# An encoder's expert stream in the first layer: five single transfers at its begin, memory jobs one pair earlier, memory weights in contiguous blocks

## The edit

Three things. The list of the first layer's stream begins with more single transfers: matrices 8, 9, 10, 11, 14 and 15 are single (before: 8 and 9), and then the slot pairs take turns in the order (4, 5), (0, 1), (6, 7). The memory jobs 1 to 5 stand in pairs 2 to 6, and the second and third memory load stand ahead of matrices 20 and 32 in the stream (before: 26 and 38). `ca_wkv` is laid out on the host so that a load reads one contiguous run per partition: blocks of 256 columns, in each the eight rows of the partition. The matmuls read it in that layout; those of the values, which multiply 512 columns at once, take two blocks with a stride between them.

```diff
-KV_PAIR = 3
+KV_PAIR = 2

-STREAM0, LAST0 = expert_stream(((KEPT,), (HALVES,), (4, 5), (6, 7), (0, 1), (HALVES,), (4,)), ((6, 7), (0, 1), (4, 5)),
-                               ((4, (0, 2)), (26, (1, 2)), (38, (2, 2))))
+STREAM0, LAST0 = expert_stream(((KEPT,), (HALVES,), (4, 5), (6, 7), (0, 1), (HALVES,), (4,), (5,), (6,), (0, 1), (7,), (HALVES,)),
+                               ((4, 5), (0, 1), (6, 7)), ((4, (0, 2)), (20, (1, 2)), (32, (2, 2))))

-    wkv_v = a["ca_wkv"].rearrange("l (p k) n -> l p k n", k=NK)
     def kv_load(sp, layer, s, c0, n):
-        sp.dma_start(slot(s)[:, 0:NK * n].rearrange("p (k n) -> p k n", k=NK),
-                     wkv_v[bass.ds(layer, 1), :, :, c0:c0 + n].rearrange("l p k n -> p (l k) n")
-                     ).then_inc(landed[s], 16)
+        sp.dma_start(slot(s)[:, 0:NK * n], a["ca_wkv"][layer, :, NK * c0:NK * (c0 + n)]).then_inc(landed[s], 16)
+
+    def kv_weights(s, n):
+        return slot(s)[:, 0:NK * n].rearrange("p (c k n) -> p k c n", k=NK, n=T)

     def kv_next_keys(pe, n, b, ks):
-        w, c0 = kv_next_w(pe, n), ((2 * n + b) % 4) * P
+        w = kv_next_w(pe, n)
         for k in ks:
-            ins = pe.matmul(ps[:, KV_BANK[n], b * T:(b + 1) * T], w[:, k, c0:c0 + P], memT1[:, k, :],
+            ins = pe.matmul(ps[:, KV_BANK[n], b * T:(b + 1) * T], w[:, k, n % 2, b * P:(b + 1) * P], memT1[:, k, :],
                             start=(k == 0), stop=(k == NK - 1))

     def kv_next_values(pe, n):
         w = kv_next_w(pe, n)
         for k in range(NK):
-            ins = pe.matmul(ps[:, KV_BANK[n], :], memT1[:, k, (n % 2) * P:(n % 2 + 1) * P], w[:, k, :],
+            ins = pe.matmul(ps[:, KV_BANK[n], :].rearrange("p (c n) -> p c n", c=2),
+                            memT1[:, k, (n % 2) * P:(n % 2 + 1) * P], w[:, k, :, :],
                             start=(k == 0), stop=(k == NK - 1))

+def column_blocks(w):
+    l, d, n = w.shape
+    w = w.reshape(l, P, NK, n // T, T).transpose(0, 1, 3, 2, 4)
+    return np.ascontiguousarray(w).reshape(l, P, NK * n)
...
+    arrays["in_ca_wkv"] = column_blocks(arrays["in_ca_wkv"])
```

More of the change, by code:

```diff
@@ L1429, in unit, with unit_kv @@
             return ring[:, MIX_SLOT[layer][u], :]
+        def unit_kv(u):
+            unit(u)
+            return kv_weights(MIX_SLOT[layer][u], 512)
         if layer == 0:
@@ L1436, in attention_pe @@
                     norm_pe(pe, 2, xn, 4)
-                w = unit(9 + n // 2).rearrange("p (k n) -> p k n", k=NK)
+                w = unit_kv(9 + n // 2)
                 for b in range(2):
-                    c0 = ((2 * n + b) % 4) * P
                     for k in range(NK):
-                        ins = pe.matmul(ps[:, n, b * T:(b + 1) * T], w[:, k, c0:c0 + P], memT[:, k, :],
+                        ins = pe.matmul(ps[:, n, b * T:(b + 1) * T], w[:, k, n % 2, b * P:(b + 1) * P], memT[:, k, :],
                                         start=(k == 0), stop=(k == NK - 1))
@@ L1445, in attention_pe @@
             for n in range(4, 8):
-                w = unit(9 + n // 2).rearrange("p (k n) -> p k n", k=NK)
+                w = unit_kv(9 + n // 2)
                 pe.wait_ge(*past("kv_evac" if n % 2 == 0 else "kv_evac_vec", n // 2 - 1))
                 for k in range(NK):
-                    ins = pe.matmul(ps[:, n % 4, :], memT[:, k, (n % 2) * P:(n % 2 + 1) * P], w[:, k, :],
+                    ins = pe.matmul(ps[:, n % 4, :].rearrange("p (c n) -> p c n", c=2),
+                                    memT[:, k, (n % 2) * P:(n % 2 + 1) * P], w[:, k, :, :],
                                     start=(k == 0), stop=(k == NK - 1))
@@ L1866, in kv_next_w @@
         pe.wait_ge(*there((0, "mem" if part == 4 else "kv", part)))
-        s = SLOT[0][("kv", part)] if part < 3 else KV_SLOT[part]
-        cols = KV_COLS[part][1]
-        return slot(s)[:, 0:NK * cols].rearrange("p (k n) -> p k n", k=NK)
+        return kv_weights(SLOT[0][("kv", part)] if part < 3 else KV_SLOT[part], KV_COLS[part][1])
     def kv_next_keys(pe, n, b, ks):
-        w, c0 = kv_next_w(pe, n), ((2 * n + b) % 4) * P
+        w = kv_next_w(pe, n)
         for k in ks:
-            ins = pe.matmul(ps[:, KV_BANK[n], b * T:(b + 1) * T], w[:, k, c0:c0 + P], memT1[:, k, :],
+            ins = pe.matmul(ps[:, KV_BANK[n], b * T:(b + 1) * T], w[:, k, n % 2, b * P:(b + 1) * P], memT1[:, k, :],
                             start=(k == 0), stop=(k == NK - 1))
@@ L1889, in kv_next_half @@
         for k in range(NK):
-            ins = pe.matmul(ps[:, KV_BANK[n], tt * T:(tt + 1) * T], m[:, k, tt * P:(tt + 1) * P], w[:, k, :],
+            ins = pe.matmul(ps[:, KV_BANK[n], tt * T:(tt + 1) * T], m[:, k, tt * P:(tt + 1) * P], w[:, k, 0, :],
                             start=(k == 0), stop=(k == NK - 1))
```

## The computation

```python
for l in range(DEPTH):                                   # DEPTH = 2
    h = h + hybrid_mixer(rms_norm(h, g_mix[l]), w_in[l], w_out[l], ...)
    h = h + memory_cross_attention(rms_norm(h, g_ca[l]), rms_norm(mem, g_mem[l]), ca_wq[l], ca_wkv[l], ca_wo[l])
    h = h + hierarchical_moe(rms_norm(h, g_moe[l]), ..., moe_w1[l], moe_w3[l], moe_w2[l])
return rms_norm(h, g_final)

def memory_cross_attention(xn, mn, wq, wkv, wo):         # wkv: 1024 x 2048; 4 heads, 256 memory tokens
    q = (xn @ wq).reshape(b, s, CA_HEADS, CA_HEAD_DIM)
    k, v = jnp.split(mn @ wkv, 2, axis=-1)
    ...
    return o @ wo

def expert_block(args):                                  # 32 experts, top 2 of one group of 8 for a token
    xblk, eid = args
    hid = jax.nn.silu(xblk @ w1[eid]) * (xblk @ w3[eid]) # w1, w3: 1024 x 512
    return hid @ w2[eid]                                 # w2: 512 x 1024
```

## The kernel as it stood

| what | value |
|---|---|
| median of three runs | 1485.91 us (1484.22 to 1489.33) |
| profiled execution | 1488.05 us, span 1486.1 us |
| PE busy | 1225.5 us (82%) |
| DVE busy | 425.7 us (29%) |
| ACT busy | 296.2 us (20%) |
| moved by DMA | 484.93 MB, mean 326 GB/s |
| share of DMA in the chain that ended last | 32% (ring<-in_moe_w 25%, arena<-in_moe_w 7%) |
| loads of memory weights, 2048 KB each | seven, median 12.2 us from issue to landing |

### One profiled run, no edit

One profiled execution on the slowest core, in us unless ns is written; L12 is line 12 of the kernel. 1 busy time (PEld: TensorE's weight loads), 2 busy tenths in 40 slices (PEclk: granted clock), 3 DMA queues, 4 the chain that ended last, 5 costly groups with the idle time before them and its releaser, 6 DMA issues.

```text
span 1486.1 us, 21431 instructions
## 1 busy us (share of the span) xinstructions
PE 1225.5 (82%) x9416; PEld 823.1 (55%) x9416; DVE 425.7 (29%) x977; ACT 296.2 (20%) x669; POOL 35.3 (2%) x43
## 2 busy tenths in 40 slices
PE   8999999997778786675789999998967757667766
PEld 7786758574546444443448785766644334434433
DVE  3776102242021121220214684125202212122122
ACT  3464102210101111100113551222101100100012
POOL 0210000000000000000000400000000000000000
PEclk9999999998989899988999999998989889888798
DMA  9434665359999999999996242862999999999996
GB/s 321 161 113 142 237 228 186 146 222 430 428 417 419 429 395 430 429 434 428 432 375 224 98 150 77 332 285 119 406 425 434 430 431 427 432 430 433 428 431 260
DMA packets 61195, 484.93 MB, mean 326 GB/s; under 512 B 13748, under 2 KB 20140, under 8 KB 46892
## 3 DMA queue, kind: packets, MB, share of 16 engines
q1 hardware_dynamic: 60812, 482.99, 79.4%
q10 hardware_dynamic: 288, 0.52, 0.1%
HBM read 481.41 MB, written 2.10 MB: 325 GB/s over the span
## 4 chain that ended last, share of the span: by engine, by line
DMA 32%; PE 26%; DVE 2%; ACT 2%; issue 1%; DVEq 0%; ACTq 0%
DMA ring<-in_moe_w 25%; PE ps L1615 8%; DMA arena<-in_moe_w 7%; PE ps L1105 4%; PE ps L2061 2%; PE ps L1468 2%; PE ps L1267 2%; PE ps L1523 2%; PE ps L1633 2%; PE ps L2074 1%; PE ps L1116 1%; PE ps L1890 0%; PE ps L1495 0%; PE ps L1821 0%; PE ps L1476 0%
## 5 line engine op out<-in xcount | busy, mean ns | idle before, releaser
L1615 PE MATMUL ps<-ring,xnT 128*32 128x256 f32 x3456 | 278.9, 476 | 192.1 <-DMA ring<-in_moe_w 183.8
L1615 PEld LDWEIGHTS ps<-ring,xnT 128*32 128x32 f32 x3456 | 147.2, 132 | 318.5 <-issue 154.3
L1105 PE MATMUL ps<-xnT,ring 128*128 128x256 f32 (+1 forms) x768 | 170.5, 381 | 2.0 <-DMA ring<-in_w_in 1.6
L1105 PEld LDWEIGHTS ps<-xnT,ring 128*128 128x128 f32 (+1 forms) x768 | 141.1, 186 | 28.9 <-issue 7.1
L1974 DVE SCALAR_TENSOR_TENSOR arena<-arena,ps 128x256 f32<-128x256 f32 x32 | 13.5, 421 | 481.6 <-ACT arena L1920 481.6
L1920 ACT ACTIVATE arena<-ps 128x256 f32<-128x256 f32 x32 | 12.3, 384 | 571.7 <-PE ps L1615 571.7
L1633 PEld LDWEIGHTS ps<-arena,xn 128*128 128x128 f32 x448 | 109.3, 335 | 10.3 <-issue 10.0
L1633 PE MATMUL ps<-arena,xn 128*128 128x128 f32 x448 | 113.2, 406 | 0.0
L1987 DVE COPY arena<-ps 32x256 f32<-32x256 f32 x128 | 54.1, 423 | 179.3 <-PE ps L2061 178.5
L2061 PE MATMUL ps<-arena 128*32 128x256 f32 x1280 | 74.7, 385 | 14.4 <-ACT arena L1929 7.6
L2061 PEld LDWEIGHTS ps<-arena 128*32 128x32 f32 x1280 | 42.0, 111 | 41.3 <-ACT arena L1929 11.4
(11 more groups left out here) (289 smaller groups left out, 1238.8 us busy)
## 6 DMA issues: line engine op xcount, KB each, us to landing
ring<-in_moe_w SPq DMA_DIRECT2D x61, 4096.0 KB, 26.1
arena<-in_moe_w SPq DMA_DIRECT2D x27, 4096.0 KB, 25.3
ring<-in_w_in SPq DMA_DIRECT2D x10, 2048.0 KB, 8.8
ring<-in_moe_w SPq DMA_DIRECT2D x10, 2048.0 KB, 13.7
ring<-in_ca_wkv SPq DMA_DIRECT2D x7, 2048.0 KB, 12.2
ring<-in_w_out SPq DMA_DIRECT2D x4, 2048.0 KB, 7.7
ring<-in_ca_wq SPq DMA_DIRECT2D x4, 2048.0 KB, 11.9
ring<-in_ca_wo SPq DMA_DIRECT2D x4, 2048.0 KB, 19.5
```

Source lines behind the costliest of these rows:

```text
L1105: ins = pe.matmul(ps[0:m, 4 + n % 2, b * T:(b + 1) * T], w[:, k, c0 + b * P:c0 + b * P + m], xnT[:, k, :], start=(k == 0), stop=(k == NK - 1))
L1615: ins = pe.matmul(out, lhs(e, k), half_of(s, k, fh), start=(k == 0), stop=(k == NK - 1))
```

## Forecast, written ahead of the run

The prediction took expert weight transfers to bound the kernel from 331 to 768 us. Its terms summed as 1485.9 - 3.8 - 2.5 - 2 = 1477.6 us; it predicted 1477.5 us, range 1472 to 1483.

## On the chip

Change in run time: -0.66%.

The changed kernel takes 1477.57 us (median of six runs, 1476.05 to 1479.54) against 1487.01 us for the kernel before in the same comparison (1484.22 to 1489.33): a ratio of 0.9934, 95% interval 0.9918 to 0.9951, so it is faster by 7.3 to 12.2 us. Bytes and matmuls are the same; the packets fall from 61195 to 53563. The new list has four single transfers more than the old one among matrices 8 to 15, six against two; the "five" of the title counts the entries added to the list, and one of them is the pair (0, 1).

A forecast was written before the change was run, and what follows sets the result against it.

The forecast's parts named there:

- The stage is bound by the transfers: From 331 us to the first layer's experts' end at 768 us, expert weight transfers bind; only queue losses can be gained.
- The gap at the begin: Before the stream fills, the queue idles 3.8 us between issues at 319.00 and 330.96; filling it gives about -3.8 us.
- The dip at the block's end: Around pair 8, DMA shares of 0.91 and 0.84 are 2.5 us idle; earlier memory jobs give about -2.5 us, perhaps less.
- The layout of the memory weights: Rows of 2 KB run at 383 GB/s against about 430; two such loads lie in the stream, -2 us.
- The strongest way to a slower kernel: Second and third memory loads, with less lead, leave the queue dry 5 us each: about 1492 us; slower given 0.05.

## Looking back

### Why the time came out as predicted, and which step of it was wrong

The forecast was 1477.5 us, and 1477.57 was measured. The main cause of the gain is one gap of the transfer queue near 325 us, which the single transfers into slots 5 and 6 fill: with the one into slot 5, and so all behind it in the queue, made to wait again, the otherwise changed kernel took 1482.76 us, 5.2 us more. But one term of the sum was wrong and two were too small, and they made up for each other; the sum also began from 1485.9 us, the median of three runs, where six runs gave 1487.01. That the forecast came within 0.1 us is luck.

- **The stage is bound by the transfers, and gains only what the queue stops losing.** This held. After the change the last expert weights land at 760.85 us, and TensorE goes on 0.13 us later; with the gap put back, the rest of the stream made up for none of it. (Before, they land at 771.96 us; the prediction had the stage end at 768.)
- **The gap at the begin was put at 3.8 us; it is worth 5 or more.** The new list of slots alone gained 7.3 us (4.9 to 9.5), and the gap put back into the whole change cost 5.2 us. The mechanism was right and the size too small: the sum took the idle share of one window, 325 to 331 us, and left the edges out. All engines were dry in it: the transfer issued at 319.00 had landed at 328.44, and the next was issued at 330.96. The next window, 331 to 335 us, ran at 270 GB/s before, which is another 4 x (1 - 270/430) = 1.5 us; with the 6 x (1 - 150/430) = 3.9 us of the first that is 5.4 us. This is that next window in the trace before:

```profile
331.00:335.00 4.00, 4.00 (x76) 2.29 (x72) 0.81 (x2) 0.72 (x2) 0.00 (x0) 1.00 0.81 270
```

- **The dip at the block's end was put at 2.5 us; it is worth nothing that the runs show.** This step failed. It took the mean share of 16 DMA engines (0.91 and 0.84 in two windows of 10 us) for a loss of the stream. The memory jobs do cause the dip: moved one pair earlier, alone, they raised both windows to 1.00. But the kernel then took 1487.49 us against 1486.50 (ratio 1.0006, 0.9990 to 1.0022), and the whole change with the jobs in their old place took 1477.21 us, no more than with them moved. The idle time only changes its place. Eight kernels were traced: before, after, and six with parts of the change. In the four with the jobs in the old place the DMA share in the last 10 us before the last expert weights land is 0.88 to 0.95; in the four with the jobs moved it is 0.57 to 0.76.

  The cause is that the engines don't keep step. A transfer reports its end in 16 steps, and the last of them releases TensorE. In the trace before, the first and the last step lie 5.4 us apart just ahead of the dip, 1.6 us just behind it, and 4.8 us at the stream's last transfer; with the jobs alone moved, they lie 5.9 us apart at the same place, are never drawn together, and are 10.1 us apart at the last transfer. So in the dip the engines that are ahead wait for those behind, and without it they wait at the stream's end.

  The slowest is held up by the dip too, but less than the mean: its transfers land 9.71 us apart in the full stream and 10.57 us across the dip of the kernel before, 0.9 us late (1.4 to 1.7 us in the three others with the dip). Two of the three pairs of kernels that differ in the jobs are level again at the stream's end, and the third keeps 0.8 us, with one trace each; the times show no difference. What holds single engines up, by 0.3 to 1.5 us at a time even where no memory load is under way, stays open.

  The Trainium skill, "DMA: Bandwidth & Descriptors", section "Why a DMA increments its semaphore by 16 and not by 1", says that a transfer runs on up to 16 engines that finish independently, and that its semaphore counts them. The traces agree: with the jobs alone moved, the 16 steps of the last transfer, issued at 744 us, run from 759.8 to 769.9 us, and the engines are busy for 0.39 to 0.54 of their time between 762 and 768 us.
- **The layout of the memory weights was put at 2 us; it measured 3.4 us (1.6 to 5.2) alone**, and 3.3 us as the difference between the whole change and all of it but the layout; added to the new list alone, it measured 2.4 us (0.8 by the medians). That the rows of 2 KB cost rate while they are under way was right, but the mean rate tells only part of it: in the two stretches of 30 us with such a load, 0.8 and 1.0 us were lost before and -0.3 and 0.2 with the new layout alone, 1.9 us together. The landings, which set when TensorE can go on, gain 3.1 us at the first of the two loads: from the last transfer ahead of it to the first expert transfer behind it 17.6 us pass before and 14.5 with the new layout, and across this load the 16 steps of a transfer spread from 2.3 to 4.9 us before and stay at 2.1 with the new layout. The load holds up some of the engines, and the slowest sets the landing. It isn't always so: with the new list alone, the rows of 2 KB left the spread at 2.7 us, and there the layout also measured least. These are single traces.
- **The strongest way to a slower kernel, a queue run dry by memory loads with less lead, did not come about.** Its own sum was off besides: 5 us at each of two loads, with the first two gains gone and the layout's 2 us kept, make 1494 us and not 1492. In the changed kernel no stretch of 30 us from 343 us on to 730 us loses more than 0.3 us against 430 GB/s.
- **The sum.** 5.2 for the gap, 0 for the dip and 3.3 for the layout make 8.5 us; 9.4 were measured (9.8 by the ratio), with an interval from 7.3 to 12.2. The forecast had 3.8 + 2.5 + 2 = 8.3.

### What to carry to other kernels

A gap of a transfer queue in which all the engines drain is real time where the stream behind it is bound by transfers; split a paired transfer so that the half whose buffer is free goes out first. A dip of the mean share of the engines by 10 or 20% is another thing: ask how long the slowest engine was idle in it (how much later than usual the next transfer lands), and look at the end of the stream, where the idle time of the faster ones comes back. And when a change has three parts, time each part alone: here the total met the forecast to 0.1 us with one of three terms worth nothing.

### What the runs showed of the hardware

The DMA engines drift apart over a long full stream. Each transfer of 4 MB reports its end in 16 steps. With the jobs alone moved, the first and the last step lie 1.8 us apart near 342 us and 10.1 us apart at the last transfer, 428 us later; most transfers keep the distance of the one before, and it grows in jumps of up to 2.6 us. A dip in which the queue runs dry for the fast engines draws them together again, to 1.6 to 1.8 us in four of four traces. So the idle time of dip and end together differs less than either: 2.5 us in the two windows of the dip and 0.5 us in the last 10 us before, 0 and 3.9 us with the jobs alone moved; over all eight traces the sum is 2.4 to 4.3 us.

A load of 2 MB in rows of 2 KB can set some engines back against the others: across the first one in the full stream the distance grew by 2.6, 2.5 and 1.6 us in three of the four kernels that have such rows (not in that with the new list alone), and by nothing in the four whose loads read one run per partition.

And the clock at one place differed between traces: the first matmuls of the stream, after the same work and the same 0.83 us of issue, were granted 0.50 to 0.54 of full clock in six of eight traces and 1.00 in two, which moves the begin of the stream by 1.9 us between the traces of the kernels before and after.
